# Triangular inverse on two 64x64 diagonal blocks per head, and solve and state products in column tiles

**Trace summary.** One profiled execution on the slowest core, in us unless ns is written; L12 is line 12 of the kernel. 1 busy time (PEld: TensorE's weight loads), 2 busy tenths in 40 slices (PEclk: granted clock), 3 DMA queues, 4 the chain that ended last, 5 costly groups with the idle time before them and its releaser, 6 DMA issues. The chain is left out here.

```text
span 1641.2 us, 25336 instructions
## 1 busy us (share of the span) xinstructions
PE 1408.8 (86%) x9026; PEld 926.9 (56%) x9027; DVE 966.4 (59%) x1534; ACT 487.2 (30%) x785; POOL 451.7 (28%) x439
## 2 busy tenths in 40 slices
PE   6999999868998889789899857994299999976987
PEld 3555566457877778678787623552155555543443
DVE  5465444368788697777968585445033333345785
ACT  3232333233343334333333112221023233231322
POOL 0122222232725356173552221111401000002321
PEclk9999999979999999999999768996599999997999
DMA  9899999897441424314230053335889998324341
GB/s 390 326 369 368 356 339 324 294 360 270 159 159 55 158 90 172 142 70 159 90 114 14 1 196 116 115 109 196 329 337 361 345 372 310 128 95 148 112 148 52
DMA packets 108914, 338.42 MB, mean 206 GB/s; under 512 B 9744, under 2 KB 43152, under 8 KB 106136
## 3 DMA queue, kind: packets, MB, share of 16 engines
q1 hardware_dynamic: 63000, 169.07, 27.6%
q0 software_dynamic: 31136, 114.57, 19.5%
q10 hardware_dynamic: 14688, 53.48, 9.0%
HBM read 204.18 MB, written 132.94 MB: 205 GB/s over the span
## 5 line engine op out<-in xcount | busy, mean ns | idle before, releaser
L303 PE MATMUL pj_ps<-pj_wh,pj_xh 128*128 128x448 f16 (+1 forms) x576 | 196.2, 341 | 14.5 <-DVE pj_wl L186 14.5
L303 PE MATMUL pj_ps<-pj_wh,pj_xl 128*128 128x448 f16 (+1 forms) x576 | 196.1, 340 | 0.0
L303 PE MATMUL pj_ps<-pj_wl,pj_xh 128*128 128x448 f16 (+1 forms) x576 | 196.1, 340 | 0.0
L1617 POOL TENSOR_TENSOR mx_ET<-mx_G,arena 128x512 f32<-128x512 f32 x80 | 132.9, 1684 | 130.4 <-ACT mx_G L1093 124.6
L2222 PE MATMUL ex_ps<-ex_w,ex_xh 128*128 x512 | 153.7, 382 | 2.6 <-issue 1.6
L186 DVE SCALAR_TENSOR_TENSOR pj_xT<-pj_xT 128x1024 f16<-128x1024 f32 x61 | 74.7, 1225 | 79.9 <-ACT pj_xT L181 79.8
L842 PE MATMUL mx_ps<-mx_M,mx_ET 128*128 128x128 f32 x672 | 90.8, 289 | 25.5 <-POOL mx_ET L1617 14.3
L857 PE MATMUL mx_ps<-mx_X,mx_MT 128*128 128x128 f32 x656 | 91.5, 283 | 17.6 <-ACT mx_X L1103 17.6
L181 ACT ACTIVATE pj_xT<-pj_xT 128x1024 f16<-128x1024 f32 x61 | 64.3, 1054 | 137.8 <-DMA pj_xT<-in_wx 109.4
L842 PEld LDWEIGHTS mx_ps<-mx_M,mx_ET 128*128 128x128 f32 x672 | 82.1, 198 | 40.0 <-POOL mx_ET L1617 31.6
L2222 PE MATMUL ex_ps<-ex_w,ex_xl 128*128 x256 | 97.8, 382 | 0.0
(11 more groups left out here) (429 smaller groups left out, 3015.9 us busy)
## 6 DMA issues: line engine op xcount, KB each, us to landing
ex_w<-ws SPq DMA_DIRECT2D x16, 2048.0 KB, 10.0
pj_xT<-in_wx POOLq DMA_DIRECT2D x61, 512.0 KB, 6.2
ws<-pj_xT POOLq DMA_DIRECT2D x61, 512.0 KB, 6.6
mx_s0T<-in_wx ACTq DMA_DIRECT2D x35, 512.0 KB, 4.6
ws<-mx_r ACTq DMA_DIRECT2D x35, 512.0 KB, 3.0
sorted_h<-mx_zero SPq DMA_DIRECT2D x32, 512.0 KB, 8.7
arena<-ws SPq DMA_DIRECT2D x16, 1024.0 KB, 13.7
ex_x<-sorted_h POOLq DMA_DIRECT2D x32, 512.0 KB, 7.4
```

The source lines that it names most:

```text
L303: mm = nc.tensor.matmul(bank[b][:, 0:width], x[:, m, k], packed(y, u, mixed)[:, k], start=(k == 0 and n == 0), stop=(k == KD - 1 and n == 2))
L1617: tt(ET[g][:], G[:, g::2, 0], m, ALU.mult).then_inc(et_g.sem, 1)
```

**Old kernel.**

- time, median of 3 runs (lowest, highest): 1646.87 us (1643.39, 1648.49)
- span of the profiled execution: 1641.2 us
- TensorE (matmul) busy: 1408.8 us, 86%
- VectorE busy: 966.4 us, 59%
- ScalarE busy: 487.2 us, 30%
- GpSimd busy: 451.7 us, 28%
- mean granted clock of TensorE: 0.936

**Task.**

```python
def rwkv7_scan(r, w, k, v, kk, a, s0):
    def step(S, inp):
        r_t, w_t, k_t, v_t, kk_t, a_t = inp
        sa = jnp.einsum('bhvk,bhk->bhv', S, -kk_t)
        S = (S * w_t[:, :, None, :] + sa[..., None] * (kk_t * a_t)[:, :, None, :]
             + v_t[..., None] * k_t[:, :, None, :])
        return S, jnp.einsum('bhvk,bhk->bhv', S, r_t)
    ...
    S, ys = lax.scan(step, s0, xs)
    return jnp.moveaxis(ys, 0, 1), S
```

**Modification.** Levels 1 to 5 keep only the two 64x64 diagonal blocks of each head, one on partitions 0 to 63 and the other on partitions 64 to 127, and each 128x128 product becomes two 64x64 products, in opposite quadrants of the TensorE array. The tiles L, ET, M, MT and X are half as wide, so the copies, masks and additions handle half the elements. The triangle's transpose is computed by products and no longer by transposing the copied triangle, and its off-diagonal block, needed only in level 6, is computed in level 2 (`lower_off`). GpSimd builds two forms of the inverse (`diagonal`) for the solve. The solve, the output and the state products write two column tiles of 64 in turn in place of one of 128. A nop stands ahead of each group of level products.

```diff
-        G = sb("G", [P, HA, 4, P])
+        G = sb("G", [P, HA, 3, P])
+        L_all = sb("L", [P, HA, HALF])
+        L_off = sb("L_off", [HALF, HA, HALF])
         scT = sb("scT", [P, HB, P])
-        ET_all, M_all, MT_all, X_all = (sb(n, [P, HA, P]) for n in ("ET", "M", "MT", "X"))
-        ET, M, MT, X = ([z[:, 4 * g:4 * g + 4] for g in range(2)] for z in (ET_all, M_all, MT_all, X_all))
-        X6 = X[1].rearrange("p a (c d) -> p (a c) d", d=64)
+        ET_all, M_all, MT_all, X_all = (sb(n, [P, HA, HALF]) for n in ("ET", "M", "MT", "X"))
+        L, ET, M, MT, X = ([z[:, 4 * g:4 * g + 4] for g in range(2)] for z in (L_all, ET_all, M_all, MT_all, X_all))
+        MTu = [z.rearrange("p (h t) -> p h t", h=HA) for z in (sb("mtu", [P, HA * HALF]), arena.part["mtu"])]
+        spread = sb("spread", [TS, 3, WA])
+        lo, hi = slice(0, HALF), slice(HALF, P)
...
-                if later(t, 1):
-                    pe.wait_ge(yb_d.sem, yb_d.at(t - 1, 3))
-                    pe.wait_ge(state_d.sem, state_d.at(t - 1, 4))
-                for g in range(2):
-                    pe.wait_ge(l_a.sem, l_a.at(t, g + 1))
-                    for h in range(4):
-                        m = nc.tensor.transpose(B[6 + g][:, h * P:(h + 1) * P], G[:, 2 * h + g, 0], ident[:])
-                    m.then_inc(l0_p.sem, 1)
                 pe.wait_ge(rot_d.sem, rot_d.at(t))
                 pe.wait_ge(turn_a.sem, turn_a.at(t, 3))
                 for q in range(4):
@@ -794,10 +810,30 @@
                 pe.wait_ge(exp_a.sem, exp_a.at(t))
                 if later(t, 2):
                     pe.wait_ge(yT_a.sem, yT_a.at(t - 2))
-                for h in range(HA):
-                    q, r = h // 2, slice(64 * (h % 2), 64 * (h % 2) + 64)
-                    m = mm(B[h % 2][:, q * P:(q + 1) * P], bT[r, q], arT[r, q, 0], start=True, stop=True)
+                nc.tensor.nop(nofuse=True)
+                for q in range(4):
+                    for c in (lo, hi):
+                        for p, r in enumerate((lo, hi)):
+                            m = mm(B[p][c, q * HALF:(q + 1) * HALF], bT[r, q, c], arT[r, q, 0, c], start=True, stop=True)
                 m.then_inc(l_p.sem, 1)
+                if later(t, 1):
+                    pe.wait_ge(yb_d.sem, yb_d.at(t - 1, 3))
+                    pe.wait_ge(state_d.sem, state_d.at(t - 1, 4))
+                nc.tensor.nop(nofuse=True)
+                for q in range(4):
+                    for c in (lo, hi):
+                        for p, r in enumerate((lo, hi)):
+                            m = mm(B[6 + p][c, q * HALF:(q + 1) * HALF], arT[r, q, 0, c], bT[r, q, c], start=True, stop=True)
+                m.then_inc(l0_p.sem, 1)
+
+            def lower_off(t):
+
+                pe.wait_ge(sc_d.sem, sc_d.at(t))
+                nc.tensor.nop(nofuse=True)
+                for q in range(4):
+                    for p, r in enumerate((lo, hi)):
+                        m = mm(B[p][lo, q * HALF:(q + 1) * HALF], bT[r, q, lo], arT[r, q, 0, hi], start=True, stop=True)
+                m.then_inc(loff_p.sem, 1)
...
                     for h in range(4):
-                        m = mm(B[2 + g][:, h * P:(h + 1) * P], ET[g][:, h], M[g][:, h], start=True, stop=True)
+                        for c in (lo, hi):
+                            m = mm(B[2 + g][c, h * HALF:(h + 1) * HALF], ET[g][c, h], M[g][c, h], start=True, stop=True)
                     m.then_inc(x_p.sem, 1)
                 if j == 1:
                     grams(t, 2)
@@ -852,12 +890,15 @@
                         pe.wait_ge(mt0_g.sem, mt0_g.at(t, 2 * g + 2))
                     else:
                         pe.wait_ge(mt_d.sem, mt_d.at(t, n - 2 + g + 1))
+                    nc.tensor.nop(nofuse=True)
                     if j < last:
                         for h in range(4):
-                            m = mm(B[4 + g][:, h * P:(h + 1) * P], MT[g][:, h], X[g][:, h], start=True, stop=True)
+                            for c in (lo, hi):
+                                m = mm(B[4 + g][c, h * HALF:(h + 1) * HALF], MT[g][c, h], X[g][c, h], start=True, stop=True)
                         m.then_inc(m_p.sem, 1)
                     for h in range(4):
-                        m = mm(B[6 + g][:, h * P:(h + 1) * P], X[g][:, h], MT[g][:, h], start=True, stop=True)
+                        for c in (lo, hi):
+                            m = mm(B[6 + g][c, h * HALF:(h + 1) * HALF], X[g][c, h], MT[g][c, h], start=True, stop=True)
...
-                    m = mm(B[2][hi, 64 * h:64 * h + 64], G[lo, 2 * (h % 4) + h // 4, 0, hi], M_all[lo, h, lo], start=True, stop=True)
+                    m = mm(B[2][hi, 64 * h:64 * h + 64], L_off[:, h], M_all[lo, h], start=True, stop=True)
...
-                    m = mm(B[6][lo, 64 * h:64 * h + 64], X6[hi, h], MT_all[hi, h, hi], start=True, stop=True)
+                    m = mm(B[6][lo, 64 * h:64 * h + 64], X_all[hi, h], MT_all[hi, h], start=True, stop=True)
...
-                for h in range(HA):
-                    q, r = h // 2, slice(64 * (h % 2), 64 * (h % 2) + 64)
-                    o = B[2][0:n, h * NA:(h + 1) * NA]
-                    if sample:
-                        mm(o, wTs[0:64, h % 2, q, 0], ident[0:64, 0:64], start=True, stop=False)
-                    elif h % 2 == 0:
-                        mm(B[2][:, h * NA:(h + 2) * NA], arT[:, q, 0], S0[:, q], start=True, stop=False)
-                    m = mm(o, G[0:n, h, 2, 0:n], vA[0:n, 2 * WA + h * NA:2 * WA + (h + 1) * NA], start=False, stop=sample or h % 2 == 1)
+                value = [vA[0:n, 2 * WA + h * NA:2 * WA + (h + 1) * NA] for h in range(HA)]
+                cols = [slice(h * NA, (h + 1) * NA) for h in range(HA)]
+                if sample:
+                    for h in range(HA):
+                        mm(B[2][0:n, cols[h]], wTs[0:64, h % 2, h // 2, 0], ident[0:64, 0:64], start=True, stop=False)
+                        m = mm(B[2][0:n, cols[h]], G[0:n, h, 1, 0:n], value[h], start=False, stop=True)
+                else:
+                    for q in range(HA // 2):
+                        mm(B[2][:, 2 * q * NA:2 * (q + 1) * NA], arT[:, q, 0], S0[:, q], start=q == 0, stop=False)
+                    for h in range(HA):
+                        for c in (lo, hi):
+                            m = mm(B[2][c, cols[h]], G[:, h, 1, c], value[h], start=False, stop=h == HA - 1)
                 m.then_inc(w_p.sem, 1)
                 if later(t, 1):
                     turn_y(t - 1, 0)
                 pe.wait_ge(w_a.sem, w_a.at(t))
+                if not sample:
+                    pe.wait_ge(mtu_g.sem, mtu_g.at(t))
                 for h in range(HA):
-                    m = mm(B[3][0:n, h * NA:(h + 1) * NA], MT[h % 2][0:n, h // 2, 0:n], wsb[0:n, h], start=True, stop=True)
+                    if sample:
+                        m = mm(B[3][0:n, cols[h]], MT[h % 2][0:n, h // 2], wsb[0:n, h], start=True, stop=True)
+                    else:
+                        for half, c in enumerate((lo, hi)):
+                            m = mm(B[3][c, cols[h]], MTu[half][:, 4 * (h % 2) + h // 2], wsb[:, h], start=True, stop=True)
                 m.then_inc(u_p.sem, 1)
...
                 if not sample:
+                    for n_in, (keys, val) in enumerate(((bt[u], [usb[:, h] for h in range(HA)]), (kt[u], value))):
+                        for h in range(HA):
+                            out = B[5][(lo, hi)[h % 2], cols[h // 2]]
+                            m = mm(out, keys[:, cols[h]], val[h], start=n_in == 0 and h < 2, stop=n_in == 1 and h >= HA - 2)
+                    m.then_inc(ds_p.sem, 1)
+                if sample:
+                    for h in range(HA):
+                        o = B[4][0:n, cols[h]]
+                        mm(o, wTs[0:64, h % 2, h // 2, 1], ident[0:64, 0:64], start=True, stop=False)
+                        mm(o, G[0:n, h, 0, 0:n], usb[0:n, h], start=False, stop=False)
+                        m = mm(o, G[0:n, h, 2, 0:n], value[h], start=False, stop=True)
+                else:
                     for q in range(HA // 2):
-                        cols, val = slice(q * P, (q + 1) * P), slice(2 * WA + q * P, 2 * WA + (q + 1) * P)
-                        mm(B[5][:, cols], bt[u][:, cols], usb[:, 2 * q:2 * q + 2], start=True, stop=False)
-                        m = mm(B[5][:, cols], kt[u][:, cols], vA[:, val], start=False, stop=True)
-                    m.then_inc(ds_p.sem, 1)
-                for h in range(HA):
-                    q, r = h // 2, slice(64 * (h % 2), 64 * (h % 2) + 64)
-                    o = B[4][0:n, h * NA:(h + 1) * NA]
-                    if sample:
-                        mm(o, wTs[0:64, h % 2, q, 1], ident[0:64, 0:64], start=True, stop=False)
-                    elif h % 2 == 0:
-                        mm(B[4][:, h * NA:(h + 2) * NA], arT[:, q, 1], S0[:, q], start=True, stop=False)
-                    mm(o, G[0:n, h, 1, 0:n], usb[0:n, h], start=False, stop=False)
```

(109 more changed lines are left out.)

**Predicted.** TensorE was taken to bound the kernel. Per tile, -0.6 us (level products), +1.7 (lower triangles), +1.4 (solve, output, state) and -2 (waits) gave +0.5, about +4 us over eight tiles: 1651 us, between 1620 and 1680.

**Outcome.** Run time went down by 3.7%.

The changed kernel takes 1580.97 us (median of four runs, 1575.79 to 1595.89) against 1646.79 us before: a ratio of 0.9626, with a 95% interval from 0.9589 to 0.9664, or 66 us less. The profiled execution took 1575.79 us; its span is 1574.1 us, 67 us less than before's 1641.2.

What follows compares the result with a forecast made beforehand.

Steps and rivals of the forecast that it cites:

- TensorE sets the pace before: Where the change acts, TensorE bounds one tile: its level products wait only 2.4 + 3.3 us for the other engines.
- A 64x64 record costs 55 ns: Level products: 16 half-size records take 0.88 us in place of 0.90, so 30 products give back 0.6 us per tile.
- The other price used as support, 71 ns with 64 columns: Price of small records: with 64x64 weights and 64 columns streamed they come every 71 ns, including the drain.
- The lower triangles add 1.7 us per tile: Lower triangles: 80 small records, 4.4 us at 55 ns, replace half-height records and transposes of at most 2.7 us.
- Solve, output and state products add 1.4 us at 65 ns: Per tile, 160 half-width records take some 10.4 us at an estimated 65 ns, against about 9.0 for 80 full ones.
- 2 of 5.7 us of waits disappear: TensorE's waits in one tile: 2 of 5.7 us go, mainly those for the mask; the others come from work order.
- The strongest way to be wrong: Opposite quadrants overlap below 55 ns: at 45 ns the 30 products save 4.8 us more per tile, about 1612 us.

**Why the prediction was wrong.**

The main cause of the measured outcome: two 64x64 float32 products in opposite quadrants of the array run side by side when their instructions alternate. At full clock a level product of 16 half-size records takes 0.47 us, 29 ns per record, against 0.90 us for the 8 records of 128x128 before. The records start in pairs, 7 ns between the two and 58 ns from pair to pair; records of one quadrant start 58 to 59 ns apart one by one. With the upper product replaced by a second run of the lower one, so that the same number of records of the same shape stood in one quadrant, a product took 0.94 us and the kernel 1706.9 us, against 1581.0 with the change and 1646.8 before. In that form the change was a loss of 3.7%. (The granted clock was also lower in that run, 0.80 against 0.88 in seven tile intervals, so not all of its 126 us are the products.)

Point by point:

- *TensorE sets the pace before.* Borne out where it was tested: taking 31 us of VectorE's work out of the kernel before left its time the same (1644.4 us, ratio 0.9991), and from one tile's solve to the next TensorE stood idle for 8.3 of 68.8 us.
- *A 64x64 record costs 55 ns, so 16 of them cost about what 8 full ones do, and 30 products give back 0.6 us per tile.* This is the step that failed. The 55 ns came from 128 records of the sample tile that alternate between two row tiles, and their stretch ran at a granted clock of 0.50, 1.2 GHz, after 4.67 us of waiting. They were set against products of a stretch at 1.00. In the trace of the kernel before the 128 records already start in pairs, 7 ns between the two and mostly 100 ns to the next pair, so the price was that of overlapped records at half clock. The changed kernel's own level products show both clocks: 53 ns per record (0.85 us by 16) in a stretch at 0.50, and 29 ns at 1.00, so that 30 products save 12.9 us per tile. The other price used as support, 71 ns with 64 columns, was the length of a row of 16 records, which all stand in one quadrant, divided by their number; after the first they start 58 to 59 ns apart, as in the run with one quadrant. The Trainium skill, "TensorEngine Tiling (Array Packing)", section Tiling Modes, says that different tiles can load weights and multiply in parallel; the trace agrees, with 29 against 59 ns. The same page of the Trainium skill says under Restrictions and Gotchas that different row tiles cannot access the same PSUM bank at the same time. Here both quadrants write one bank, each its own 64 partitions, and a pair still takes 58 ns, no longer than one record alone, so the measurement decides.
- *The lower triangles add 1.7 us per tile.* Wrong by the same price. Before, the products and transposes took 1.10 + 0.90 us; after, the two sets of 32 records take 0.51 and 0.58 us and the off-diagonal one about half a us, in all 0.4 us less.
- *Solve, output and state products add 1.4 us at 65 ns.* Wrong: from 10.9 us per tile (2.73 + 1.84 + 1.89 + 4.41 for w, u, state and output) to 7.5 (2.17 + 1.09 + 1.08 + 3.11), each sum with the products of the old state, whose number did not change. In alternating column tiles a record costs 32 to 34 ns. With one column tile after the other, those of w and u cost 57 ns.
- *2 of 5.7 us of waits disappear, those for the mask above all.* Wrong in sign. Ahead of the level products the waits of one tile rose from 5.7 to 8.6 us, those for GpSimd's mask from 1.9 to 4.8, and TensorE's idle time from one tile's solve to the next from 8.3 to 13.1 us.
- *The strongest way to be wrong* was named, an overlap of quadrants, but sized at 45 ns and 1612 us; measured were 29 ns and 1581 us.

Where the rest of the gain went: by the rows at full clock TensorE has 16.7 us less per tile (12.9 + 3.4 + 0.4). Its busy time falls by only 12.1 us, with a granted clock of 0.88 in place of 0.98, which fits the difference but was not tested alone. The time from one tile's solve to the next falls by 7.3 (68.8 to 61.5), since 4.8 us more of waits stand in it. One of those waits is an order on GpSimd. In the changed kernel two powers of the previous tile's variance wait for VectorE, the masks of level 3 wait behind them, and TensorE waits for the masks; timelines of GpSimd and TensorE:

```profile
735.01 1.02 POOL L1711 TENSOR_TENSOR mx_rs<-mx_var,mx_halves 128x4 f32<-128x4 f32 x1 [6.26 <-DVE mx_var L1456]
736.01 1.64 POOL L1713 TENSOR_TENSOR mx_rs<-mx_var,mx_halves 128x8 f32<-128x8 f32 x1
737.61 4.93 POOL L1678 TENSOR_TENSOR mx_ET<-mx_L,arena 128x256 f32<-128x256 f32 x3
```

```profile
740.33 1.12 PE L880 MATMUL mx_ps<-mx_M,mx_ET 64*64 64x64 f32 x16 [4.28 <-POOL mx_ET L1678]
742.00 1.12 PE L880 MATMUL mx_ps<-mx_M,mx_ET 64*64 64x64 f32 x16 [0.55 <-POOL mx_ET L1678]
742.88 1.09 PE L897 MATMUL mx_ps<-mx_X,mx_MT 64*64 64x64 f32 x16
743.73 1.09 PE L901 MATMUL mx_ps<-mx_MT,mx_X 64*64 64x64 f32 x16
```

GpSimd stood for 6.26 us until VectorE had the variance, TensorE then for 4.28 us until the mask was there, and behind that wait its products take 0.85 us from start to start in place of 0.47 (742.88 to 743.73): the stretch from 740.3 to 744.6 has a granted clock of 0.50. With the powers moved behind the masks the kernel took 1564.3 us, 17 less. That VectorE's length is a second part is not shown: zeros in place of five weight conversions per tile gave 11 us in the changed kernel and nothing before, but the seven tile intervals of the profiled execution stayed as long (430.0 us against 430.5). TensorE's wait ahead of a tile's third group of transposes, for ScalarE's copy of an earlier group, is another part of the idle time: 31.1 us in seven tiles (21.3 put down to ScalarE, 9.8 to no engine), before 15.0 (2.1 and 12.9); to take it away was not tried.

How much of the gain comes from the half-size operations of the other engines alone stays open. They did get shorter (the copy of X from 582 to 370 ns, an addition from 419 to 284), but with the quadrants' overlap gone they did not make up for TensorE.

**What to carry to other kernels.**

Before a row is used as a price, look up the granted clock of its own stretch: a row behind a long wait may stand at half clock. Where two small products have different rows and different columns of the array, alternate them instruction by instruction; here the same float32 records in one quadrant cost twice as much. When the engine that sets the pace gets much faster, follow the waits that remain to the engine that holds them, since an order that cost little before (14.3 us of waits for the masks in seven tiles) can cost more (26.2).

**What the runs showed of the hardware that was not expected.**

Records that go round all four quadrants came at 16 ns each with 64 columns streamed (32 in 0.51 us), against 29 in two opposite quadrants, 34 in two column tiles and 59 in one quadrant, all float32 at a granted clock of 1.00. With the four lower products of a group ahead of the four upper ones the overlap was not undone, since the last records of one product ran alongside the first of the next one in the other quadrant (about 0.62 us per product, between 0.47 and 0.94).

TensorE's granted clock fell although its records became more numerous: 0.98 before, 0.88 with quadrants alternating, 0.80 with all level products in one quadrant, where its busy share of the seven intervals was the highest (489.8 of 531.2 us). In that last kernel a wait does not explain the lower clock everywhere: from 740 to 763 us TensorE was busy for 21.4 of 23 us at a granted clock of 1.00, with no listed wait above 0.71 us, and from 763.7 us on the clock was 0.50. What explains it was not tested.
